# Another order of steps in the convolution mix, and its tables fetched between the attention heads

### Which function is being tuned?

```python
xn = _rmsnorm(x, norm_g[i]); proj = xn @ w_in[i] + b_in[i]
# hyena
v, x1, x2 = split(short_conv(hy_in))
y = x1 * _fft_conv(v, k_f[:, 0], skip[0])      # k_f: rFFT of filters made by a small MLP, times a decay
y = x2 * _fft_conv(y, k_f[:, 1], skip[1])
# attention: 3 dilated groups x 8 heads, QK-norm, ALiBi, one softmax over all groups
o = _dilated_attention(q, k, v, slopes)
merged = sigmoid(mg_h) * (y * silu(g_h)) @ w_hy_out + sigmoid(mg_a) * (o * silu(g_a)) @ w_at_out
x = x + merged @ w_out
```

### What does the change do?

The tables of the mix are fetched after the score table of head 2 has been issued, no longer after that of head 7. In the mix, `taps` 0 and 1 of a chunk move into the end of the preceding period, which gains a period k = -3 in front; `first 0 1` comes before `inverse 1`; `first 1 0` and `first 1 1` are placed otherwise among `filter` and `taps`; `second 1 0..3` are spread with one or two `spectrum` steps between them, and six in place of four `spectrum` steps stand before `own`.

```diff
@@ attention, sync @@
                     sync.dma_start(table[:, e % 2, :], io["alibi"][e]).then_inc(table_in[e % 2], 16)
-                fetch_next(sync)
+                    if e == 2:
+                        fetch_next(sync)
@@ mix_period @@
-    c, b, f = k, k + 1, k + 2
+    c, b, f, e = k, k + 1, k + 2, k + 3
...
-    of(f, "taps", 0)
     of(c, "last", 0)
     of(c, "last", 1)
-    of(f, "taps", 1)
+    of(f, "filter", 0)
     of(c, "first", 1, 0)
-    of(f, "filter", 0)
-    of(c, "first", 1, 1)
     of(f, "taps", 2)
     of(f, "filter", 1)
+    of(c, "first", 1, 1)
+    of(f, "taps", 3)
     of(b, "second", 0, 0)
-    of(f, "taps", 3)
     of(f, "filter", 2)
     of(b, "second", 0, 1)
     of(f, "filter", 3)
...
     of(f, "first", 0, 0)
+    of(f, "first", 0, 1)
     of(b, "inverse", 1)
-    of(f, "first", 0, 1)
     of(c, "second", 1, 0)
+    of(e, "taps", 0)
     of(c, "second", 1, 1)
-    for g in range(4):
+    for g in range(2):
         of(f, "spectrum", g)
-        if g % 2:
-            of(c, "second", 1, 2 + g // 2)
+    of(c, "second", 1, 2)
+    for g in range(2, 4):
+        of(f, "spectrum", g)
+    of(c, "second", 1, 3)
+    of(e, "taps", 1)
+    for g in range(4, 6):
+        of(f, "spectrum", g)
     of(c, "own")
-    for g in range(4, 8):
+    for g in range(6, 8):
         of(f, "spectrum", g)
     of(c, "own_last")
@@ mix_steps @@
-    for k in range(-2, CHUNKS):
+    for k in range(-3, CHUNKS):
         mix_period(step, k)
```

### What does the profiler show before the change?

How to read it: one execution, slowest core, us unless ns; L and a number is a source line. 1 busy time by engine, 2 the same in 40 slices (tenths; PEclk the granted TensorE clock), 3 DMA queues, 4 the chain that set the end, 5 groups by cost and what they waited for, 6 DMA issues and landing times. The chain is left out here.

```text
span 882.4 us, 13703 instructions; the slowest of 8 cores (872.3 to 882.4 us)
## 1 busy us (share of the span) xinstructions
PE 733.2 (83%) x5780; PEld 584.6 (66%) x5780; DVE 442.1 (50%) x500; ACT 305.5 (35%) x375; POOL 137.7 (16%) x200
## 2 busy tenths in 40 slices
PE   3689999999998999998798667887888887765676
PEld 2579888999998998886487233554555554534454
DVE  4933565536539984465323304254555545444473
ACT  6712223315444563344323031433233333302141
POOL 4030000000000000000000335261615243000000
PEclk9589999999999999999669687999989999967588
DMA  8632122224432454298328174585674836581060
GB/s 248 213 113 77 43 96 96 72 96 143 144 108 96 144 191 143 64 293 228 118 73 230 48 194 117 143 204 137 146 190 94 221 77 163 158 199 39 26 247 24
DMA packets 64975, 120.35 MB, mean 136 GB/s; under 512 B 5490, under 2 KB 39506, under 8 KB 64018
## 3 DMA queue, kind: packets, MB, share of 16 engines
q1 hardware_dynamic: 56146, 94.26, 36.7%
q0 software_dynamic: 8768, 25.22, 10.7%
HBM read 81.18 MB, written 6.82 MB: 100 GB/s over the span
## 5 line engine op out<-in xcount | busy, mean ns | idle before, releaser
L120 DVE TENSOR_TENSOR win_split<-win_raw,win_split 128x2048 fp32r<-128x2048 f32 x40 | 91.3, 2289 | 51.4 <-ACT win_split L116 51.4
L1317 DVE TENSOR_TENSOR products<-psum,spectra 128x1024 f32<-128x1024 f32 x48 | 58.5, 1218 | 80.6 <-PE psum L1152 80.1
L116 ACT ACTIVATE win_split<-win_raw 128x2048 fp32r<-128x2048 f32 x40 | 76.2, 1912 | 44.1 <-PE psum L618 25.5
L1054 POOL TENSOR_TENSOR filter_folded<-filter_taps 128x512 f32<-128x512 f32 x48 | 60.0, 1273 | 158.7 <-DVE filter_taps L1306 146.6
L337 PE MATMUL psum<-xa_high,win_split 128*128 128x512 f32 x192 | 78.3, 408 | 2.7 <-PEq L155 2.7
L594 PE MATMUL psum<-xe_high,win_split 128*128 128x128 f32 (+2 forms) x320 | 60.8, 286 | 3.5 <-DVE win_split L120 3.5
L1296 DVE TENSOR_TENSOR filter_taps<-psum,decay_chunk 128x1024 f32<-128x1024 f32 x24 | 29.3, 1220 | 59.7 <-PE psum L1086 46.9
L1116 PE MATMUL psum<-filter_mid,dft_sb 128*64 128x256 f32 x384 | 49.7, 412 | 6.9 <-DMA filter_mid<-stage_filter 5.6
L594 PEld LDWEIGHTS psum<-xe_high,win_split 128*128 128x128 f32 x320 | 51.6, 196 | 4.3 <-DVE win_split L120 4.1
L339 PE MATMUL psum<-xa_high,win_split 128*128 128x256 f32 x192 | 54.3, 283 | 0.0
L618 PE MATMUL psum<-win_split,xe_high 128*128 128x512 f32 x144 | 47.7, 409 | 7.8 <-DVE win_split L120 7.8
(11 more groups left out here) (205 smaller groups left out, 1661.0 us busy)
## 6 DMA issues: line engine op xcount, KB each, us to landing
win_raw<-in_w_in SPq DMA_DIRECT2D x40, 1024.0 KB, 6.3
decay_chunk<-in_decay SPq DMA_DIRECT2D x6, 1024.0 KB, 10.1
filter_mid<-stage_filter SPq DMA_DIRECT2D x24, 256.0 KB, 7.8
filter_mid<-stage_filter POOLq DMA_DIRECT2D x24, 256.0 KB, 8.1
x_tok<-in_x_nat SPq DMA_DIRECT2D x8, 512.0 KB, 7.9
alibi_head<-in_alibi SPq DMA_DIRECT2D x8, 512.0 KB, 3.9
wout_raw<-in_w_out SPq DMA_DIRECT2D x4, 1024.0 KB, 12.8
v_tok_d<-z_tok POOLq DMA_DIRECT2D x6, 512.0 KB, 3.0
```

Source lines behind the costliest of these rows:

```text
L116: act.activation(self.slot(u)[:, 0, :], self.raw[u % self.n_raw][:], ACT.Copy).then_inc(self.high_done, 1)
L120: dve.tensor_tensor(self.slot(u)[:, 1, :], self.raw[u % self.n_raw][:], self.slot(u)[:, 0, :].bitcast(F32), ALU.subtract).then_inc(self.lo ...
L1054: pool.tensor_tensor(folded[:, slots(n), h].rearrange("p j o c -> p j (o c)"), tapped[:, n % 2, 0].rearrange("p j o c -> p j (o c)"), tapp ...
L1317: dve.tensor_tensor(prod.rearrange("p (x k) n -> p x k n", x=2), ps[:, 4 + g % 2, :].rearrange("p (x n) -> p x n", x=2).unsqueeze(2).to_br ...
```

### How fast was the old version?

| | before |
|---|---|
| time, median of 3 (range) | 890.99 us (889.12 to 908.91) |
| profiled execution: time, span | 884.26 us, 882.4 us |
| cores, span | 872.3 to 882.4 us |
| PE busy | 733.2 us (83%) |
| DVE busy | 442.1 us (50%) |
| ACT busy | 305.5 us (35%) |
| POOL busy | 137.7 us (16%) |
| mean granted clock, cores | 0.889 to 0.906 |

### What was expected?

TensorE was taken to set the pace in both the mix and the attention heads. From 891 us, the mix gives -16 and attention, with the early fetch, +6: 881 us, range 869 to 892.

### Did it help?

Faster: a run takes 0.78% less time than it did.

| | before | after |
|---|---|---|
| time, median | 889.13 us (20 runs) | 882.32 us (20 runs) |
| ratio, 95% interval | | 0.9922 [0.9898, 0.9946] |
| span of the slowest core | 882.4 us | 877.8 us |
| PE busy | 733.2 us (83%) | 735.1 us (84%) |
| heads: first score matmul to first matmul of the mix | 56.2 us | 72.2 us |

The four stretches are means over the eight cores of the profiled execution; the span and PE busy are those of its slowest core, core 7 before and core 5 after. The heads lost 16.0 us, the mix gained 7.7 + 14.7 = 22.4 us. (The last matmul of the mix before the change ends at 833 us on core 7; from 835 us TensorE is in the output projection.) The first score matmul also started 2.1 us later than before (mean of the cores). This start moves between executions: with the new order alone, which changes nothing ahead of it, it was 2.4 us later too.

A forecast was written before the change was run, and what follows sets the result against it.

The forecast's parts named there:

- new order, in the mix: Mix: less TensorE waiting, 3 us for each of five periods and 2 us in the first; -16 us.
- stall of head 3: Heads: head 3's score table lands near 462 us behind the mix's transfers, scores masked at 452.8 us before; about 10 us.
- matmuls at the low clock behind it: Heads: the early fetch keeps the clock low for longer, slowing score matmuls; 5 us.
- wait for the last table of the mix: After the heads: TensorE's wait for the last table comes back; 5.3 us.
- faster first matmuls of the mix: Start of the mix: first matmuls no longer follow an idle stretch; some 4 us back.
- the wait for the filter that a DMA regroups: First period of the mix: early taps fill the wait for the regrouped filter; 2 us.
- the early folding of two tap pairs: Mix: two of four tap pairs folded one period early, so `filter 0` and `filter 1` find them ready; no separate size.
- the wait ahead of `inverse 1`: Mix: `first 0 1` fills this wait, while VectorE's product chain still stands ahead of `inverse 0`; no separate size.

The follow-up runs named there:

- moved data steps alone: Kernel before with only filter 0, first 1 0, first 1 1, taps 3, first 0 1 and spectrum steps reordered; taps 0 and 1 and fetch unchanged: 874.81 us against 890.01 us, 0.9848.

### Why was the prediction right in sum, and which terms were mis-sized?

The forecast was 881 us; 882.32 us was measured, a ratio of 0.9922 to before. The main cause of that small step is a cancellation: the new order alone takes the kernel from 890.0 to 865.1 us (0.9732), the early fetch alone makes it 900.4 us (1.0121). The forecast had this mechanism: TensorE idles less in the mix, and the score table of attention head 3 lands late because the mix's 5 MB stand ahead of it in the queue. That its sum came within 1.5 us is luck: both parts were sized about 6 us too small, with opposite signs; what was to come back at the start of the mix did not; and the forecast took 10 us from 891 us, while 6.8 us from 889.1 us were measured.

| us, means of the cores | forecast | measured |
|---|---|---|
| new order, in the mix | -16 | -22.0 |
| stall of head 3 | +10 | +10.9 |
| matmuls at the low clock behind it | +5 | +8.2 |
| wait for the last table of the mix | -5.3 | -3.7 |
| faster first matmuls of the mix | -4 | -0.4 |

(The 22.4 us that the mix gained are split by the run with the early fetch alone, whose fill was 0.4 us shorter. Some 0.6 us of idle time in the heads and a start 2.1 us later stand in no row.)

**The new order, forecast -16 us.** The forecast gave 3 us to each of five periods and 2 us to the first, which makes 17 us; its sum used 16. Idle time of TensorE between steps was the right thing to count: in the mix its wait for taps that GpSimd folds fell from 25.8 to 11.6 us, that ahead of `own` from 15.9 to 9.8 us (core 7). The size was off in the periods behind the fill, where 3 us each had been forecast: the two full ones gave 4.1 us each, and the next 6.6 us, of which 2.3 us are tap matmuls that now stand a period earlier. What was not in the sum: TensorE's busy time fell too, by 8.4 us in the whole mix (mean of the cores, 255.2 to 246.8 us), beside 14.0 us of idle time. No work was removed; the granted clock was higher (0.84 to 0.88 in the fill, 0.87 to 0.88 in the periods). In a full period before the change the idle time was 9.3 us on every core, while the busy time came out near 37.3, 38.9 or 40.5 us; of the 4.1 us that such a period gained, 2.9 us are idle time and 1.2 us busy time. Whether the busy time fell by the clock alone was not tested apart.

**The fill, right by number only.** This is the stretch from the first matmul of the mix to the first `own_last`. It gave 7.7 us, where 2 + 3 + 3 = 8 us had been forecast (the first and two of the five periods lie in it). But the 2 us were to come from the wait for the filter that a DMA regroups, and that wait only fell from 5.9 to 5.4 us (mean of the cores). What fell was the wait for folded taps, from 12.8 to 6.5 us.

**Which steps of the order earn it.** The prediction put the early folding of two tap pairs first. Alone, it took 0.4 us of idle time from a full period and left its length at 48.2 for 48.1 us; it paid in the fill, 4.5 us. The moved data steps alone took 3.2 to 3.7 us from every period with filter work and brought the kernel from 890.0 to 874.8 us (0.9848). They also cut the wait for folded taps from 25.6 to 17.9 us (mean of the cores) with no tap folded a period early. The order suggests why: `first 1 1` now stands between `filter 1` and `filter 2`, and `taps 3` one TensorE step further ahead of `filter 3`, so GpSimd has longer to fold; no run moves them alone. The wait ahead of `own` fell by the data steps, which put two more `spectrum` steps before it: it was 9.2 us with them alone and 15.7 us with the early taps alone, for 15.9 us before (core 7). Both together gave 4.1 us for a full period, somewhat more than either.

**The waits ahead of the two halves of `inverse`.** The prediction put `first 0 1` into the wait ahead of `inverse 1` and said that VectorE's products would still hold `inverse 0`. Both held: on core 7 the wait ahead of `inverse 1` fell from 14.0 to 9.5 us, but that ahead of `inverse 0` rose from 3.5 to 12.4 us, so that the two together cost 4.4 us more than before. The gains of the order lie in the other waits.

**The stall of head 3, forecast 10 us, measured 10.9 us of TensorE's idle time (mean of the cores).** The reading of the queue was right. On core 7 the small 256 KB transfer that had taken 19.2 us to land took 20.1 us again, and the head's table issued behind it 20.9 us, for 3.3 us at the shortest. With a buffer for each head's table and all eight ahead of the mix's tables, the heads took 53.6 us in place of 72.2 us under the same traffic. The Trainium skill states under "DMA: Bandwidth & Descriptors", section "Queues, rings and completion order", that on each transfer engine the descriptors of one issuing queue are consumed in ring order. The trace agrees: the table issued behind 5 MB at 442.6 us landed at 463.5 us.

**The clock after the stall, forecast 5 us, measured 8.2 us.** TensorE's busy time in the heads rose from 47.7 to 56.0 us (mean of the cores) as the granted clock fell from 0.80 to 0.69. Core 7, from which the forecast was drawn, had still been at a low clock at that point before the change and lost only 8.6 us in the heads. Core 3 had been at 1.00 from 450 us on, was at 0.50 until 490 us after the stall, and lost 22.5 us.

**The wait for the last table, forecast 5.3 us back, measured 3.7 us.** TensorE's idle time ahead of the first matmul of the mix was 5.5 us in the mean and is 1.8 us: the table no longer holds it, but its own sequencer still does, which the forecast put at nothing.

**The faster start of the mix, forecast 4 us back, measured 0.4 us.** With the early fetch alone the fill was 128.5 us for 128.9 us. On core 7 the first six matmuls took 5.27 us for 5.28 us: the wait for the last table was gone, but the granted clock was 0.50 all the same from 500 to 510 us, behind two short waits of TensorE at the end of the heads (1.6 and 1.8 us).

### What carries over to other kernels?

A prefetch has a place in a queue: in this kernel what was issued behind it on the same queue landed only after the prefetch. Put the small transfers that the running stage needs next ahead of it, with buffers enough that they can be issued at once. A stall in a matmul stage costs its length and then the low clock behind it, here 8 us of slower matmuls in the mean; read that from several cores, since a core that is already slow at that point hides it. When steps are reordered, look at a period in the middle: moving work from one end of the period to the other took 0.4 us of idle time from it here, while steps placed inside a neighbour's wait took 2.0 us. A first or last period that got shorter may only have lost work to its neighbour.

### What did the runs show of the hardware?

- After the stall, core 3's clock stayed at 0.50 while PE was busy 10.00 of 10 us in two stretches running, from 470 to 490 us. An engine busy all the time by the trace is not at once granted the full clock.
- Transfers at 286 to 320 GB/s with the 16 transfer engines full did not visibly slow the heads: core 0 ran 75 matmuls from 450 to 460 us at 320 GB/s (each head table in a buffer of its own), and core 3 before the change 73 at 75 GB/s, both at a granted clock of 1.00.
